# A routed-expert kernel: GpSimd issues each gather two blocks ahead, and before the adding DMA of the older block

## The diff under test

GpSimd issues one more gather ahead of its loop. In step i it then gathers block i+2 (not i+1) into `xg[i % 2]`, once the slots of block i+2 are known and the transposes of block i are done, and only then issues the adding DMA of block i-2. The other edits are at the end: the number of blocks less two is kept too, so that ScalarE and VectorE wait there for the adding DMAs of either buffer by its own count, and GpSimd waits for one more gather.

```diff
-        nblk = small("nblk", 1, I32)
+        nblk = small("nblk", 2, I32)
...
+            n_less_2 = act.value_load(nblk[0:1, 1:2], min_val=NE - 2, max_val=MAX_BLOCKS - 2)
...
             act.wait_ge(s_e2, last)
-            act.wait_ge(s_sc[0], 16 * (n_blocks // 2))
+            act.wait_ge(s_sc[1], 16 * (n_less_2 // 2))
             rows_out(1)
             act.wait_ge(s_e2, last + 1)
+            act.wait_ge(s_sc[0], 16 * (n_blocks // 2))
             rows_out(0)
...
-                step(v.tensor_copy(nblk[:], rsm[:, PE_, NE - 1:NE]))
+                step.run(v.tensor_copy(nblk[:, 0:1], rsm[:, PE_, NE - 1:NE]))
+                step(ts(nblk[:, 1:2], rsm[:, PE_, NE - 1:NE], -2.0, None, ALU.add))
...
             hidden(0)
-            dve.wait_ge(s_ey, last)
+            dve.wait_ge(s_sc[1], 16 * (n_less_2 // 2))
             pick_rows(last - 1, 1)
...
             gather(1)
+            gp.wait_ge(s_slot, 3)
+            gp.wait_ge(s_xgt, 1)
+            gather(0)
...
             def pair(j):
                 for i, b, ticks in ((2 * j + 1, 1, 4 * j - 1), (2 * j + 2, 0, 4 * j + 1)):
                     first = isinstance(i, int) and i == 1
-                    reached(gp, s_slot, i + 2)
-                    reached(gp, s_xgt, i)
+                    reached(gp, s_slot, i + 3)
+                    reached(gp, s_xgt, i + 1)
                     settled(0 if first else ticks)
-                    gather(1 - b)
+                    gather(b)
                     if first:
                         continue
                     reached(gp, s_ey, i - 1)
...
             gp.wait_ge(s_sc[1], 16 * (n_blocks // 2))
+            gp.wait_ge(s_xg[0], 16 * (n_blocks // 2) + 32)
             gp.wait_ge(s_xg[1], 16 * (n_blocks // 2) + 16)
```

More of the change, by code:

```diff
@@ L1716, in _ @@
             n_blocks = dve.value_load(nblk[0:1, 0:1], min_val=NE, max_val=MAX_BLOCKS)
+            n_less_2 = dve.value_load(nblk[0:1, 1:2], min_val=NE - 2, max_val=MAX_BLOCKS - 2)
             def hidden(b):
```

## The program it belongs to

```python
def routed_experts(h, w_router, router_bias, w1, w3, w2):
    ...                                   # top-6 experts of each token: e_idx, weights w_sel
    def expert_block(args):
        tok, wt, e = args
        xb = h[tok]                       # gather of the block's token rows
        yb = swiglu(xb, w1[e], w3[e], w2[e])
        return yb * wt[:, None]
    ys = lax.map(expert_block, (tok_buf, w_buf, block_e))
    return jnp.zeros_like(h).at[tok_buf].add(ys.reshape(n_rows, d))   # adding scatter
```

## The kernel as it stood

| what | before |
|---|---|
| time, median of 3 runs | 1696.28 us |
| the profiled execution: its own time / span | 1703.9 / 1702.1 us |
| PE, DVE, ACT, POOL busy | 1509.5, 950.4, 595.1, 479.8 us |
| mean granted TensorE clock, of full speed | 0.944 |
| first and last transpose of the expert stage begin at | 645.7 and 1613.8 us |
| 645 to 1620 us: moved by DMA | 263.34 MB, 270 GB/s |
| gather, issue to landing, shortest / median / longest | 4.3 / 9.8 / 14.4 us |
| DMAs into the two sums, issue to landing, same | 2.6 / 9.1 / 15.6 us |
| 950 to 1000 us: DMA share, rate, TensorE clock | 1.00, 344 GB/s, 0.97 |
| 1200 to 1250 us: the same | 0.65, 203 GB/s, 1.00 |

### Profiler output for the unedited kernel

How to read it: one execution, slowest core, us unless ns; L and a number is a source line. 1 busy time by engine, 2 the same in 40 slices (tenths; PEclk the granted TensorE clock), 3 DMA queues, 4 the chain that set the end, 5 groups by cost and what they waited for, 6 DMA issues and landing times.

```text
span 1702.1 us, 24886 instructions
## 1 busy us (share of the span) xinstructions
PE 1509.5 (89%) x5962; PEld 942.0 (55%) x5964; DVE 950.4 (56%) x1880; ACT 595.1 (35%) x886; POOL 479.8 (28%) x504
## 2 busy tenths in 40 slices
PE   6898999999899998888999988989999998999930
PEld 3555454454444446666666666756676666766620
DVE  4454555313333547565775756565565556677719
ACT  5101000112211115444554544444444445456512
POOL 0980000000000002342433333332333333334334
PEclk9898999999999998999999999999999999999975
DMA  9612334302302517797898897777777779799854
GB/s 311 172 41 96 97 112 141 107 0 111 142 38 111 199 60 298 234 323 251 282 332 263 278 311 269 206 251 246 211 231 272 242 251 308 232 346 327 253 155 189
DMA packets 115860, 353.10 MB, mean 207 GB/s; under 512 B 22825, under 2 KB 59626, under 8 KB 90866
## 3 DMA queue, kind: packets, MB, share of 16 engines
q1 hardware_dynamic: 90058, 279.30, 43.5%
q0 software_dynamic: 24048, 68.71, 18.4%
q10 hardware_dynamic: 1720, 4.67, 0.7%
HBM read 309.68 MB, written 61.36 MB: 218 GB/s over the span
## 4 chain that ended last, share of the span: by engine, by line
PE 59%; DMA 21%; issue 8%; DVE 5%; POOL 3%; ACT 2%; SPq 1%; ACTq 0%; DVEq 0%; POOLq 0%
DMA xg<-h_d,slot_id 20%; PE ps L998 14%; PE ps L1226 10%; PE ps L1075 6%; PE ps L1210 4%; PE ps L1212 4%; PE ps L1211 4%; PE ps L1198 4%; PE ps L1154 2%; POOL ffn_d L1868 2%; PE ps L957 2%; PE ps L914 2%; PE ps L1175 1%; DVE x L1755 1%; PE ps L1125 1%
## 5 line engine op out<-in xcount | busy, mean ns | idle before, releaser
L1226 PE MATMUL ps<-w2t,hidT 128*128 x664 | 330.0, 643 | 1.5 <-ACT yo L841 1.5
L1706 DVE TENSOR_TENSOR w_parts<-w_raw,w_parts (+1 forms) x256 | 296.5, 1220 | 45.7 <-ACT w_parts L807 39.9
L1210 PE MATMUL ps<-w_parts,xgh 128*128 (+1 forms) x664 | 294.4, 443 | 5.4 <-DVE xgl L1697 5.4
L1888 POOL TENSOR_TENSOR pwt<-pwt 128x1 f32<-128x1 f32 x165 | 129.4, 784 | 589.6 <-ACT yo L841 581.8
L807 ACT ACTIVATE w_parts<-w_raw (+1 forms) x256 | 249.7, 1046 | 49.5 <-issue 45.7
L1212 PE MATMUL ps<-w_parts,xgl 128*128 (+1 forms) x664 | 262.2, 395 | 0.0
L1211 PE MATMUL ps<-w_parts,xgh 128*128 (+1 forms) x664 | 260.3, 392 | 0.0
L998 PE MATMUL ps<-hT,win 128*128 128x512 f32 x576 | 251.4, 593 | 1.5 <-ACT U L696 0.8
L1226 PEld LDWEIGHTS ps<-w2t,hidT 128*128 128x128 f32 x664 | 129.4, 206 | 136.2 <-issue 136.2
L1868 POOL DMA_INDIRECT ffn_d<-yo,row_id x83 | 178.5, 2150 | 18.4 <-issue 18.1
L998 PEld LDWEIGHTS ps<-hT,win 128*128 128x128 f32 x576 | 107.9, 190 | 132.2 <-issue 131.0
(11 more groups left out here) (319 smaller groups left out, 1529.0 us busy)
## 6 DMA issues: line engine op xcount, KB each, us to landing
w_raw<-in_w SPq DMA_DIRECT2D x128, 1024.0 KB, 9.5
w2t<-in_w SPq DMA_DIRECT2D x64, 1024.0 KB, 9.1
wada<-in_w_ada SPq DMA_DIRECT2D x16, 1024.0 KB, 5.3
win<-in_w_in SPq DMA_DIRECT2D x18, 512.0 KB, 6.1
ada<-in_w_ada SPq DMA_DIRECT2D x4, 2048.0 KB, 16.9
ffn<-ffn_d SPq DMA_DIRECT2D x16, 512.0 KB, 9.3
ffn_d<-zrow SPq DMA_DIRECT2D x10, 512.0 KB, 5.0
x_tok<-in_x SPq DMA_DIRECT2D x8, 512.0 KB, 6.4
```

Of the source, the lines that this page charges most:

```text
L1210: t.matmul(ps[:, b, :], xgh[b][:, k, :], high[:, :, k, :], start=(k == 0), stop=False)
L1226: mm = t.matmul(ps[:, 6 + n, :], hidT[b][:, k, :], w[:, bass.ds(third(e) * FK + k, 1), n * 512:(n + 1) * 512], start=(k == 0), stop=(k == ...
L1706: tt(w_parts[:, bass.ds(low, W13 // 4)], raw[:, bass.ds(low - W_LO, W13 // 4)], w_parts[:, bass.ds(high_of(e) + n * (W13 // 4), W13 // 4)] ...
L1888: tt(pwt[:, 2, 0:1], pwt[:, 3, 0:1], pwt[:, 3, 0:1], ALU.mult).then_inc(s_tick, 1)
```

## Forecast, written ahead of the run

The prediction took TensorE to pace the expert stage, standing still only for late gathered rows. It summed -66 - 18 + 10 = -74 us, so 1622 us, range 1595 to 1664 us.

## On the chip

Run time went down by 6.5%.

The changed kernel takes 1587.62 us (median of 4 runs, 1585.96 to 1589.63) against 1696.47 us (median of 4 runs, 1694.67 to 1699.2): a ratio of 0.935 (95% interval 0.9329 to 0.937), 108.9 us faster.

The account below looks back on a forecast made before the run.

Parts of the forecast that it names:

- yo copy, then the issue of the adding DMA, then the gather: GpSimd's order before the change, said to start the gather 12.2 us after the transposes, making it 4.1 us late.
- I keep a rest: 66 of the 77.5 us go: TensorE's waits for gathered rows in the expert stage: 66 us saved, some kept as the gather may queue behind an adding DMA.
- 33 us are lost: Expert stage, waits aside: 968 us against 857 us for 83 undisturbed blocks, the loss put to clock and start.
- I take 18 back: Of the 33 us lost to TensorE's lower clock and the stage's start, 18 us were to be regained.
- 10 us given back: Where experts of one block follow each other, weights or the adding DMA would be late instead, costing 10 us.
- The three terms: The parts of the forecast sum: -66 us of waits, -18 us of clock and start, +10 us given back.
- The other side: Slower case, 1706 us, chance 0.04: adding DMA behind a gather lands beyond 15.6 us, and VectorE waits and delays weights.
- its 30 blocks: In the slower case, the blocks in which VectorE's wait delays the next weights by 3 us each.
- 10 us of unsaved waits: In the slower case, waits that the change would fail to save, 10 us, added to the delayed weights.

## Looking back

### Why the range was too high

The main cause of the 109 us is that gathers landed after TensorE was ready for their rows, and the change ends that. Before it, TensorE waited 77.5 us for gathered rows in 29 waits, and 34.5 us more were lost in matmuls at a lower clock behind such waits. Three things together made the gathers late. They were issued 11.8 us after the transposes that empty the buffer, which left 8.9 us of the 20.7 us between these transposes and the reader. An adding DMA of GpSimd's own queue had begun its issue some 3 us ahead. And the weight stream ran beside both. So a gather took 9.8 us in the middle and 14.4 us at most. The change issues it at 4.8 us, which leaves it 15.9 us, with the adding DMA behind it, and the longest transfer falls to 10.1 us: no wait for gathered rows is left. The runs side by side (issue: median, from the starts of the instructions in the timelines; left: 20.7 us less the issue; landing and waits from the trace):

| kernel | issue | left | landing, median / longest | TensorE's waits for it: us, times | time |
|---|---|---|---|---|---|
| before | 11.8 | 8.9 | 9.8 / 14.4 | 77.5, 29 | 1696 us |
| before, weight loads cut to an eighth | 11.7 | 9.0 | 5.9 / 10.2 | 4.9, 2 | 1590 us |
| before, adding DMAs of an eighth of the bytes | 11.6 | 9.1 | 7.7 / 10.6 | 3.5, 3 | 1586 us |
| after, gather held back to the next step | 11.6 | 9.1 | 8.7 / 11.3 | 25.4, 24 | 1618 us |
| after, gather waits for the yo copy too | 8.4 | 12.3 | 8.4 / 10.7 | 0 | 1587 us |
| after | 4.8 | 15.9 | 8.4 / 10.1 | 0 | 1588 us |

Before the change 11.8 and 9.8 us add up to more than 20.7 us, and yet not every gather was waited for, as a wait moves the next reader back too: behind the late transposes at 1295.71 us the next ones began 13.1 us later, not 10.3.

To take one thing away was enough in three ways. With the bytes of the adding DMAs cut to an eighth, or the weight loads cut to an eighth, or the adding DMA behind the gather (which brings the issue from 11.8 to 8.4 us, the wait for the yo copy still in front), nearly the whole gain is there. Late issue beside the weight stream, with the adding DMA behind the gather, still costs 25.4 us of waits and 31 us of time. So the time of issue is a cause, but alone it makes less than a third of the 109 us. What divides that row of 1618 us from the row of 1696 us is the adding DMA that stands ahead of the gather: at nearly the same time of issue the median landing is 1.1 us and the longest 3.1 us shorter. No run issued a gather early with an adding DMA right ahead of it, so what that would cost isn't known.

Point by point:

- That TensorE waits for gathered rows (77.5 us, and 5.4 us for anything else), and that the gather is late by its place on GpSimd, was right, though the place also made the transfer longer. After the change TensorE waits 7.4 us in the stage, none of it for a gather.
- The prediction named as the cause the chain "yo copy, then the issue of the adding DMA, then the gather". The wait for the yo copy costs nothing without the link behind it: with it put back in front of the gather the kernel took 1587.17 us. The adding DMA between the two made the difference: the gather left 3.4 us later with it (11.8 against 8.4 us, of which its issue took up to 2.4 us), and took up to 14.4 us, not 10.7. The prediction reckoned only with the time of issue and left the transfer as it was, at 12.6 us or 14.4 at most.
- "It may queue behind the older adding DMA, so I keep a rest: 66 of the 77.5 us go." This step failed. Its own numbers put even the longest transfer of before at 19 us of 20.7, and nothing supported a rest; 77.5 of 77.5 us went. 11.5 us of the error.
- "33 us are lost" to the lower clock and the start of the stage, "I take 18 back". The term was mis-sized twice. From the first to the last transposes are 82 steps, not 83, so the undisturbed stage is 847 us and the loss beside the waits 968 - 847 - 77.5 = 43.5 us. And all but a few us came back: the stage now takes 850.8 us, 34.5 us of it shown as shorter matmuls. The start of the stage was blamed for part of the 33 us with no row for it. Some 22 us of the error.
- "10 us given back" to late weights or adding DMAs failed. The stretch at 307 GB/s and a DMA share of 0.92 has TensorE busy 780.00 of 780 us. SyncE's weight loads had room: the queue still waits for TensorE to free a buffer, 472.6 us for the first product's weights (519.1 before) and 101.5 us for the second's (219.5). The busy DMA engines had cost time through the gathers instead: with the weight loads cut to an eighth in the old order these landed in 5.9 us, not 9.8.
- The three terms add up to some 43 us; the error was 34 us, since the profiled execution, which the terms were read from, was 7.4 us slower than the median from which they were taken, and the one of after 1.0 us faster than its own.
- The range failed for a reason of its own: with all waits and all of the 33 us gone the prediction's own sum gives 1586 us, and yet 1595 was its lower end. What the trace allowed as the full gain lay outside.
- The other side, at 1706 us, had the adding DMA behind the gather land beyond 15.6 us and VectorE wait for it. Neither came: the DMAs into the sums landed in at most 15.1 us, and VectorE waited for them once, for 1.6 us. Its terms don't give 1706 us either: its 30 blocks delayed by 3 us each, on top of 1622 us, make 1712 us, before the 10 us of unsaved waits.

The clock is the part that isn't proportional. Before the change, TensorE was busy 1.55 us of 5 and then ran at a granted clock of 0.50 (1.2 GHz) from 1295 to 1301 us, and the transposes and the second product behind the wait took 1.97 and 5.23 us against 0.90 and 3.54 in the stage after the change: a wait of 4 us was followed by 2.8 us of slower matmuls. The Trainium skill, "TensorE: Matmul & The Clock Gate", Part 1, says that idleness throttles the array to 1.2 GHz and activity releases it; the 0.50 behind the long wait agrees. Chain of before, 1250 to 1350 us:

```profile
1295.71 1.97 PE ps L1198 x8
1297.87 5.23 PE ps L1226 x8
...
1308.83 0.90 PE ps L1198 x8
```

The length of a wait alone doesn't tell whether the clock falls. Timelines of TensorE show its transposes behind four waits, three of before and then one of the kernel with the gather held back (1618 us); the wait is in the brackets, and about 1.2 us is their time at the upper clock, nearly 2 us at the lower:

```profile
770.03 1.16 PE L1198 MATMUL ps<-ident,xg 128*128 128x128 f32 x8 [3.07 <-DMA xg<-h_d,slot_id]
804.13 1.16 PE L1198 MATMUL ps<-ident,xg 128*128 128x128 f32 x8 [2.54 <-DMA xg<-h_d,slot_id]
874.32 1.95 PE L1198 MATMUL ps<-ident,xg 128*128 128x128 f32 x8 [2.03 <-DMA xg<-h_d,slot_id]
```

```profile
719.87 1.97 PE L1200 MATMUL ps<-ident,xg 128*128 128x128 f32 x8 [2.59 <-DMA xg<-h_d,slot_id]
```

The granted clock was 1.00 from 770 to 778 us and from 805 to 809 us, but 0.50 from 875 to 877 us, and in the kernel with the gather held back 0.50 from 720 to 722 us. That was the only one of its 24 waits for a gather behind which the clock fell, and the other 23 were of 2.2 us or less.

Not settled: how the adding DMA ahead makes the gather take longer, whether the gather waits behind its bytes in the queue or shares the engines with them. Its place alone, without its bytes, is not enough: the narrow adding DMAs kept the place, and the gather landed in 7.7 us. With all their bytes, but behind the gather, it landed in 8.7 us. The Trainium skill, "DMA: Bandwidth & Descriptors", section "Two DMAs through the same engine are not ordered", says that in one queue of one engine descriptors start in order but are pipelined; a gather that took 9.8 us in the middle behind a whole adding DMA and 7.7 us behind a narrow one fits, and no run here separates this from the load on the engines.

### What to carry to other kernels

For each prefetch, write down when its buffer is free, when it is issued, how long it takes and when its reader is due; if the sum is close to the limit (here 11.8 + 9.8 us against 20.7 us), curing one of its terms can bring nearly the whole gain, and the cheapest here was to move another DMA, with its wait, from in front of it to behind it. When a stage could run at an undisturbed pace that some of its stretches already show, that pace is the bound of the gain, and it belongs inside the range: waits cut out of TensorE, when it is busy nearly all the time, give back the clock too (34.5 us on top of 77.5 us here). A wait named at the head of a chain is not thereby the cost, as the link behind it, here the adding DMA, can be the one to move.

### What the runs showed of the hardware that was not expected

- An indirect gather of 128 rows of 4 KB had a longest landing of 14.4 us when issued some 3 us behind an adding DMA, and of 10.1 to 11.3 us in the orders with the adding DMA behind it; its median moved only from 9.8 to between 8.4 and 9.1 us.
- Behind a wait of 4 us the granted clock was 0.50 for about 6 us. Behind waits of 2.03 and 2.59 us it fell to 0.50 too, and behind others of 2.54 and 3.07 us it stayed at 1.00.
- A 128x832 float32 multiply of GpSimd in each step went with an average of 1451 ns, not 1220, for VectorE's 128x1024 operations, and the kernel took 24 us more, though GpSimd had the time to spare.
